# Contiguous dense tiles, and another order of small work in the first groups

## The diff under test

The dense tiles lie one behind the other in SBUF (tile, chunk, token) where they lay side by side within each chunk (chunk, tile and token). The right operand of the first product becomes three runs of 128 columns where it was one of 384. On ScalarE the two diagonals of a group stand ahead of the copy of the next query and ahead of the eviction of a turned tile. In mixing groups gelu stands ahead of the square root, the weights ahead of the modulation, and TensorE's two V rows ahead of the turning of the tile.

```diff
-        dense_h = first_place[:, 4 * D:4 * D + ND * D].rearrange("p (k n) -> p k n", k=KC)
+        dense_h = first_place[:, 4 * D:4 * D + ND * D].rearrange("p (i k n) -> p i k n", i=ND, k=KC)
...
-                    sp.dma_start(dense_h[:, :, i * P:(i + 1) * P], t["h2T"][n]).then_inc(dense_in.sem, 16)
+                    sp.dma_start(dense_h[:, i], t["h2T"][n]).then_inc(dense_in.sem, 16)
...
-                    for n in mixed_at(g):
-                        turn(n)
                     batches = batches_of(g)
...
                     value_row(2 * g + 1)
+                    for n in mixed_at(g):
+                        turn(n)
...
-                        last = nc.tensor.matmul(ps_a, u_ring[:, b % 2, k, :], dense_h[:, k, :], start=(k == 0),
+                        last = nc.tensor.matmul(ps_a, u_ring[:, b % 2, k, :], dense_h[:, :, k, :], start=(k == 0),
                                                 stop=(k == KC - 1))
...
-                    for n in mixed_at(g):
-                        root_next(n)
                     if g == T_GROUPS + 2:
                         root_last(1)
                     gelu_rows(g)
+                    for n in mixed_at(g):
+                        root_next(n)
                     for c in choices_of(g):
                         if c + 1 < EARLY_CHOICES:
                             take_scores(c + 1)
-                        if c + 2 < EARLY_CHOICES:
-                            take_query(c + 2)
-                    for n in mixed_at(g):
-                        evict_turned(n)
...
                         nc.scalar.activation(diag[:, k % DIAG, :], ident[:], ACT.Copy,
                                              scale=wt[:, g % 4, k % GROUP:k % GROUP + 1]).then_inc(diagonal.sem, 1)
+                    for c in choices_of(g):
+                        if c + 2 < EARLY_CHOICES:
+                            take_query(c + 2)
+                    for n in mixed_at(g):
+                        evict_turned(n)
...
                     for n in mixed_at(g):
+                        weigh(g)
                         modulate(n)
...
-                    weigh(g)
+                    if not mixed_at(g):
+                        weigh(g)
```

## The computation

```python
def block(xb):                                   # 128 tokens of 1024
    q = (xb @ wq).reshape(T, PEER_HEADS, PEER_DQ)
    s1 = einsum('thd,kd->thk', q[..., :half], k1); s2 = ...
    v1, i1 = top_k(s1, 16); v2, i2 = top_k(s2, 16)
    cand = v1[..., :, None] + v2[..., None, :]   # 256 sums, the best 16 are kept
    vs, flat = top_k(cand, 16)
    e = expert numbers of the 16 kept
    gate = softmax(vs)
    a = einsum('td,thkd->thk', xb, u_tab[e])
    w = gate * gelu(a)
    return einsum('thk,thkd->td', w, v_tab[e])
```

## Baseline

| | us |
|---|---|
| time, median of 3 (lowest to highest) | 3328.8 (3328.0 to 3334.63) |
| the profiled execution: time / span | 3327.34 / 3325.6 |
| TensorE matmuls busy | 2863.0 (86%) |
| VectorE busy | 2786.6 (84%) |
| ScalarE busy | 728.6 (22%) |
| matmul of 384 columns, L1917, 2048 of them: busy / mean of one | 707.4 / 0.500 |
| load of a function's table on ScalarE before the square root, L1966: mean of 7 | 1.283 |
| loads of the three dense tiles, L1730: issue to landing, least / median / most | 36.5 / 42.7 / 63.3 |

### One profiled run, no edit

How to read it: one execution, slowest core, us unless ns; L and a number is a source line. 1 busy time by engine, 2 the same in 40 slices (tenths; PEclk the granted TensorE clock), 3 DMA queues, 4 the chain that set the end, 5 groups by cost and what they waited for, 6 DMA issues and landing times.

```text
span 3325.6 us, 34937 instructions
## 1 busy us (share of the span) xinstructions
PE 2863.0 (86%) x11061; PEld 1647.8 (50%) x11061; DVE 2786.6 (84%) x6414; ACT 728.6 (22%) x1607; POOL 1081.4 (33%) x929
## 2 busy tenths in 40 slices
PE   6998999985888888888668989998999999999980
PEld 5864454443555555554334545554455545545540
DVE  3667898875888889999777988988898898889889
ACT  2312222311333334434200111111111111111111
POOL 0003565531111212223433333433434343334333
PEclk8998999987999999989889999999999999999995
DMA  9646998887666657999989999999999999999996
GB/s 402 229 159 230 353 372 301 286 297 273 230 222 219 244 216 270 347 341 345 391 341 394 382 387 409 409 400 368 417 392 405 401 412 385 389 398 413 411 385 267
DMA packets 272215, 1121.61 MB, mean 337 GB/s; under 512 B 24032, under 2 KB 96288, under 8 KB 188576
## 3 DMA queue, kind: packets, MB, share of 16 engines
q0 software_dynamic: 129024, 805.36, 61.8%
q1 hardware_dynamic: 143008, 314.01, 25.6%
HBM read 1072.57 MB, written 46.71 MB: 337 GB/s over the span
## 4 chain that ended last, share of the span: by engine, by line
PE 42%; DMA 19%; DVE 9%; DVEq 2%; issue 2%; ACT 2%; SPq 1%; POOL 0%; ACTq 0%; POOLq 0%
PE banks L1917 14%; DMA hT_then_w_out<-in_u_turned 13%; PE banks L1929 8%; PE banks L1875 6%; PE banks L1815 6%; PE acc L1929 4%; DMA scratch_gates<-hT_then_w_out 3%; PE banks L1833 3%; DVE late_vectors L2212 2%; DVE room L2190 2%; DVEq L2204 1%; DMA room<-in_uv,room 1%; SPq L1730 1%; DMA scratch_gates<-late_vectors 1%; DVE hT_then_w_out L2229 1%
## 5 line engine op out<-in xcount | busy, mean ns | idle before, releaser
L1796 POOL DMA_INDIRECT room<-in_uv,room x640 | 822.5, 1285 | 1729.6 <-DVE late_vectors L2212 986.5
L1917 PE MATMUL banks<-hT_then_w_out 128*128 128x384 f32 x2048 | 707.4, 500 | 132.7 <-DMA hT_then_w_out<-in_u_turned 132.3
L2212 DVE SCALAR_TENSOR_TENSOR late_vectors<-room,wt,late_vectors 128x1024 f32<-128x1024 f32 x460 | 590.8, 1284 | 43.9 <-issue 1.8
L1917 PEld LDWEIGHTS banks<-hT_then_w_out 128*128 128x128 f32 x2048 | 389.7, 195 | 435.4 <-DMA hT_then_w_out<-in_u_turned 181.1
L2190 DVE CUSTOM_DVE_ANT_0 room<-room,h 128x1024 f32<-128x1024 f32 x384 | 463.6, 1219 | 43.1 <-DMA room<-in_uv,room 40.9
L1929 PE MATMUL banks<-hT_then_w_out 128*128 128x512 f32 x1024 | 460.3, 592 | 0.0
L1875 PE MATMUL banks<-room 128*128 128x512 f32 x704 | 355.0, 650 | 78.3 <-ACT room L2026 77.7
L1135 PE MATMUL banks<-hT_then_w_out,w 128*128 128x512 f32 x736 | 335.2, 615 | 7.5 <-ACT seen L1267 3.6
L2190 DVE CUSTOM_DVE_ANT_0 room<-room,next_h 128x1024 f32<-128x1024 f32 x256 | 311.0, 1220 | 35.8 <-DMA room<-in_uv,room 32.9
L1929 PEld LDWEIGHTS banks<-hT_then_w_out 128*128 128x128 f32 x1024 | 194.7, 190 | 245.2 <-issue 245.2
L1123 POOL DMA_INDIRECT room<-in_uv,cexpert x252 | 239.5, 950 | 167.9 <-DVE acc L1353 86.9
(11 more groups left out here) (360 smaller groups left out, 3034.0 us busy)
## 6 DMA issues: line engine op xcount, KB each, us to landing
hT_then_w_out<-in_u_turned SPq DMA_DIRECT2D x128, 512.0 KB, 11.4
hT_then_w_out<-in_uv SPq DMA_DIRECT2D x128, 512.0 KB, 7.9
w<-in_w_in SPq DMA_DIRECT2D x49, 512.0 KB, 6.4
room<-in_w_ada SPq DMA_DIRECT2D x12, 2048.0 KB, 17.1
late_vectors<-scratch_gates SPq DMA_DIRECT2D x32, 768.0 KB, 15.2
scratch_gates<-hT_then_w_out SPq DMA_DIRECT2D x6, 2048.0 KB, 32.7
scratch_gates<-late_vectors SPq DMA_DIRECT2D x6, 2048.0 KB, 17.3
room<-in_uv,room POOLq DMA_INDIRECT x640, 10.1
```

Of the source, the lines that this page charges most:

```text
L1796: nc.gpsimd.indirect_dma_start(out=uv[:, row % RING, :], out_offset=None, in_=t["uv"], in_offset=bass.IndirectOffsetOnAxis(ap=expert[:, j ...
L1917: last = nc.tensor.matmul(ps_a, u_ring[:, b % 2, k, :], dense_h[:, k, :], start=(k == 0), stop=(k == KC - 1))
L2212: nc.vector.scalar_tensor_tensor(out=sums, in0=value, scalar=weight, in1=sums, op0=ALU.mult, op1=ALU.add).then_inc(added.sem, 1)
```

## On the chip

The edit saved 0.5% of the run time.

| | before | after |
|---|---|---|
| time, median of 12 runs each (lowest to highest), us | 3328.4 (3318.42 to 3337.6) | 3311.6 (3297.62 to 3321.83) |
| ratio, with its 95% interval | | 0.995 (0.9932 to 0.9967) |
| the profiled execution: time / span, us | 3327.34 / 3325.6 | 3308.57 / 3306.8 |

The kernel is faster by 0.5%, or some 16.6 us of 3328.4 (11.0 to 22.6 by the interval). Single runs of one kernel differ by 20 to 30 us, so one pair of profiles says where time moved, and the intervals say how much it is worth.

A forecast was written before the change was run, and what follows sets the result against it. VectorE was taken to set the pace at the first dense block. Loads 17 us plus choosing groups 14 less mixing groups 6 made 25 us off 3328.4, giving 3304 us, range 3286 to 3323.

The forecast's parts named there:

- the main mechanism: Dense tile loads: with 4 KB runs for 512-byte ones, tiles and U block are on chip when TensorE ends its rows.
- The term for the loads: Dense tile loads before the first dense block: 17 us won, taken between VectorE's 20.1 us and 12 us if DMA alone paces.
- The step that missed: First dense block: VectorE reaches the first weights at about 1677 us and gains its 20.1 us stand.
- The term for the first groups: The 36 first groups: 0.5 us in each of 29 choosing groups, 14 us won; seven mixing groups, 6 us lost.
- its main term: Loads of the dense tiles before the first dense block: 17 us won.
- Its second term: Reordered small work in the 36 first groups: 14 us won in choosing groups less 6 us lost in mixing ones.
- The way in which the kernel would have become slower: First product: three 128-column runs read, say, 10% slower; its 707 us grow by 71, time about 3375 us; slower 0.09.

## Afterwards

### Why the prediction was right, and where its sum was off

The time fell to 3311.6 us where 3304 was forecast, within the range of 3286 to 3323; the gain is 16.6 us, two thirds of the 25 that were summed. The place and the main mechanism were right: the kernel is faster because the three dense tiles arrive in time. With the contiguous tiles alone it was 12.3 us faster (7.0 to 17.6); with the new order alone 1.3 us (from 7.3 faster to 4.7 slower); with both 16.6 (11.0 to 22.6). In the trace of before VectorE stood 20.1 us at the first dense block, where it multiplies by the gates; with contiguous tiles it does not stand there at all, and with the order alone it stands 18.4 us.

Why the tiles were late was told only in half. The prediction put it on 512-byte runs that held the queue. The counts show the condition under which they do: while the gathers always have a packet ready, the DMA engines take as many packets from either queue (778 and 778 in 15 us), so 3,072 small packets needed as many large ones beside them. With the first U block issued ahead of the strided tiles that block landed in 18.2 us and TensorE still stood 44.3 us, so the tiles were late in their own right. With the stores of gates cut to an eighth of their bytes the same strided tiles landed in 11.5 us (median; before 42.7), because they met a gather queue that was often empty; in the kernel before a 2 MB store stood ahead of the tiles on their queue through that pause of the gathers.

The term for the loads, 17 us, was high beside the 12.3 of the contiguous tiles alone, though within their interval (7.0 to 17.6). The step that missed is that VectorE, freed of its stand, would reach the first block's gates at about 1677 us, as it had before: it reached them at 1684.4. Tiles and blocks that come in larger packets take bandwidth from the gathers on which VectorE lives (3.98 MB between 1632 and 1647 us, before 5.69); its waits for gathered rows between 1610 and 1700 us grew from 13.2 to 21.8 us. From group 84 to the first block the kernel needs 66 us where it needed 79.7, so some 13.7 of the 20.1 us remain. The prediction also gave 12 us, from a stretch of 70 us behind the loads in which the DMA engines moved 328 GB/s where they later move 398, for the case that they alone set the pace. That can be read as the same loss counted in bytes: the stretch now has 409 GB/s, and 70 x (1 - 328/409) is 13.9 us. No run tells the two readings apart.

The term for the first groups, 14 us won in 29 choosing groups less 6 us lost in the mixing ones, failed in two steps. The first is a size: by group 47 the new order had won 3.0 to 4.5 us, not 8. TensorE's wait of 0.85 us for the diagonals vanished as foreseen, and so did VectorE's waits for gelu where it had had them. But there was less to win: up to group 35, beside one long wait at the start (18.5 us, after the change 17.5), VectorE had waited for gelu in 14 groups, 12.9 us in all, and not 0.5 us in each of 29 that could be saved. And 9.5 us of waits for gelu came back: 0.27 us in each mixing group, and 0.4 to 2.0 us in the group behind it, whose gelu now stands behind the eviction of the turned tile and the load of its table. The loss in the mixing groups was put in the wrong place too: the waits for the square root grew only from 8.5 to 9.5 us in seven groups, and the V rows there ran no faster, eight matmuls in 5.85 us on the mean where it was 5.90. The second was not in the sum at all: what the first groups win is spent behind them. From group 36 on ScalarE fills buffers of gates that come free when a 2 MB store has landed, and the store that was issued 4.4 us earlier landed no earlier (1338.5, before 1338.0); ScalarE waited 10.9 us for it instead of 5.7, and the gain of group 47 was gone at group 48. With stores of an eighth of the bytes, in one execution of either order, the gain stayed: 3.4 us at group 48 and 5.2 at group 84. With full stores 1.5 us were left at group 84, on the mean of three executions of the old order and two of the new, less than the 3.6 us by which those three differ. So the forecast came true by its main term. Its second term, 8 us, came out at 1.3 in the time (from 7.3 faster to 4.7 slower), and that the total still lies within the range is owed to a range of 37 us.

The way in which the kernel would have become slower, a first product that reads three runs more slowly than one, did not come about: 501 ns for a matmul, before 500.

What stays open: the two parts alone add up to 13.6 us and the whole to 16.6; the intervals are wider than the difference. Why the earlier store landed no earlier was not taken apart; that the landing of the store sets ScalarE's wait is seen in the traces, and that its bytes matter is seen with the thin stores, but not which traffic held it back. The stores too go in packets of some 512 bytes (1,027 packets and 0.53 MB on SyncE's queue between 1316 and 1320 us, beside 148 packets and 1.11 MB of gathers), so they may wait in turns as the tiles did; no run tested that.

### What to carry to other kernels

Where two DMA queues are busy at once, look at the size of a packet on each and not only at the bytes: the queue with small packets gets few bytes beside one with large packets. Here tiles of 512 KB, at the same place and behind the same store, landed in 42.7 us (median) with 512-byte runs and in 16.3 us with runs of 4 KB. Lay the tile out so that the run is long, if the reader takes the strided operand at no cost. And before a gain in one stage is added to a sum, look for the next thing behind it that waits for something other than that stage: here a buffer that comes free with a store. A wait that is to be saved "in each of 29 groups" is better counted in the trace: it stood in 14.

### What the runs showed of the hardware that was not expected

Strided 512-byte loads were not slow as such: three tiles of 1,024 packets each landed in 11.5 us (median) where the gathers left gaps, and in 42.7 us behind a store of 2 MB and beside a full gather queue. A right operand of three separate runs of 128 columns cost TensorE nothing that shows (501 and 500 ns on the mean of 2,048 matmuls).
